# A two-layer decoder trunk on 8 cores: LayerNorm squares of later tiles from hook 3 on, SiLU one unit behind VectorE, merge gates projected two units ahead, and w_out's sums and roots a unit back

## The edit

1. Two more buffers for squares, `sqx`, used by the LayerNorm's squares alone (a ring of five with the three `sq`). In `LN_PLAN` the squares of tile 1 are taken one a hook from hook 3 on instead of from hook 7; TensorE's sums of a chunk come two hooks after its square, and not before the unit behind the previous tile's variance (`sum_hook`). In group 1 tile 1's mean and variance move from hook 16 to 13 and tile 2's from 23 to 22.
2. ScalarE takes a chunk's SiLU one hook behind VectorE (`applied(G, h - 1)`).
3. TensorE projects the merge gates two units ahead (`AHEAD`); ScalarE takes the first gate's tanh before the merge units and each next one behind the hook.
4. In w_out tile 1's sums of squares go one unit further back, and ScalarE takes a tile's root after the first square of the next tile (tile 1) or after its third (tile 2). VectorE's first norm chunk of a tile moves from d = 2 to d = 3.

```diff
-LN_PLAN = {2: ((0, 8, 5, 6, 1), (7, 2, 12, 14, 1)),
+LN_PLAN = {2: ((0, 8, 5, 6, 1), (3, 1, 12, 14, 1)),
...
+def sum_hook(G, t, c):
+
+    before = LN_PLAN[G.nt][t.idx - 1][2]
+    return max(square_hook(G, t, c) + 2, before + 1)
...
-                        if u == square_hook(G, t2, c) + 1:
+                        if u == sum_hook(G, t2, c):
                             ln_sum(c, t2)
...
+            merges = merge_units(G)
+            for d, t in merges[:AHEAD]:
+                merge_gate(d, t)
+            for u, (d, t) in enumerate(merges):
+                i = (g, l, d, t.idx)
+                wc = weight("wco", g, l, d // 2)
                 b = take(("wco",) + i)
                 pe.wait_ge(S["cso"], (g, l, t.idx, NCH - 1))
                 dense(b, wc, d % 2, K.cs, t, "wco", i)
                 freed[b] = (S["gam"], i)
+                for d2, t2 in merges[u + AHEAD:u + AHEAD + 1]:
+                    merge_gate(d2, t2)
...
-                while len(pend) > (0 if t.idx < 2 else 3):
+                while len(pend) > (0, 1, 3)[t.idx]:
                     norm_sum(*pend.pop(0))
...
-        i = len(sqs)
-        if i >= 3:
-            act.wait_ge(*sqs[i - 3])
+        ring = K.sq if sig == "sq" else K.sq + K.sqx
+        i = turn[sig] % len(ring)
+        turn[sig] += 1
+        if i in sqs:
+            act.wait_ge(*sqs[i])
...
-                while hook[1] < min(applied(G, h), NCH * G.nt):
+                while hook[1] < min(applied(G, h - 1), NCH * G.nt):
                     ln_apply(hook[1])
...
-            for d, t in merge_units(G):
-                gate("ga", "c", "sgc", "gat", (g, l, d, t.idx), t.n, half=True)
+            merges = [(g, l, d, t.idx) for d, t in merge_units(G)]
+            gate("ga", "c", "sgc", "gat", merges[0], G.tiles[0].n, half=True)
+            for u in range(len(merges)):
                 ln_work()
+                for i in merges[u + 1:u + 2]:
+                    gate("ga", "c", "sgc", "gat", i, G.tiles[i[3]].n, half=True)
             for d, t in by_tile(G):
                 act.wait_ge(S["xo"], (g, l, d, t.idx))
                 square_x("n2", G, l, d, t)
-                if d == NCH - 1:
-                    root("n2", G, l, t)
+                if d == (0 if t.idx == 1 else 2) and t.idx > 0:
+                    root("n2", G, l, G.tiles[t.idx - 1])
+            root("n2", G, l, G.tiles[-1])
...
-                    for c in {2: (0,), 3: (1, 2), 4: (3,), 5: (4, 5), 6: (6,), 7: (7,)}.get(d, ()):
+                    for c in {3: (0,), 4: (1, 2), 5: (3, 4), 6: (5, 6), 7: (7,)}.get(d, ()):
```

More of the change, by code:

```diff
@@ L172, in __init__ @@
             self.spool = one.enter_context(nc.sbuf_tensor("spool", [128, NCH, NSEQ * 15], BF16))
+            self.sqx = [one.enter_context(nc.sbuf_tensor(f"sqx{i}", [128, 512], BF16)) for i in range(2)]
         self.act = sb("act", [128, NF, MAXT])
@@ L343, in down_units @@
     return [(d, t) for d in range(n) for t in G.tiles] + [(d, t) for t in G.tiles for d in range(n, NCH)]
-LN_PLAN = {2: ((0, 8, 5, 6, 1), (7, 2, 12, 14, 1)),
-           3: ((0, 8, 5, 6, 1), (7, 1, 16, 17, 1), (18, 2, 23, 25, 2))}
+LN_PLAN = {2: ((0, 8, 5, 6, 1), (3, 1, 12, 14, 1)),
+           3: ((0, 8, 5, 6, 1), (3, 1, 13, 14, 1), (15, 2, 22, 24, 2))}
+AHEAD = 2
 def ab_hook(G, t):
@@ L513, in ln_sum @@
                 pe.wait_ge(S["lsq"], i)
-                nc.tensor.matmul(K.bank[7][:, 0:t.n], lhsT=K.onesD[:, :], rhs=K.sq[sq_slot(K, ("ln",) + i)][:, 0:t.n],
+                nc.tensor.matmul(K.bank[7][:, 0:t.n], lhsT=K.onesD[:, :], rhs=(K.sq + K.sqx)[sq_slot(K, ("ln",) + i)][:, 0:t.n],
                                  start=(c == 0), stop=(c == NCH - 1)).then_inc(S["ls"].hit(i), 1)
@@ L559, in pe_program, with merge_gate @@
                     for c in range(NCH):
-                        if u == square_hook(G, t2, c) + 1:
+                        if u == sum_hook(G, t2, c):
                             ln_sum(c, t2)
-            for u, (d, t) in enumerate(merge_units(G), len(mix_units(G))):
+            def merge_gate(d, t):
                 i = (g, l, d, t.idx)
-                wg, wc = weight("ga", g, l, d // 2), weight("wco", g, l, d // 2)
+                wg = weight("ga", g, l, d // 2)
                 b = take(("ga",) + i)
@@ L573, in pe_program @@
                 freed[b] = (S["gam"], i)
+                for d2, t2 in merges[u + AHEAD:u + AHEAD + 1]:
+                    merge_gate(d2, t2)
                 for t2 in G.tiles[1:]:
                     for c in range(NCH):
-                        if u == square_hook(G, t2, c) + 1:
+                        if u + len(mix_units(G)) == sum_hook(G, t2, c):
                             ln_sum(c, t2)
@@ L681, in act_program @@
     nc, act, S, bk = K.nc, K.act_e, K.s, K.bk
-    sqs, sgs, accs, accgs, gls, rss = [], [], [], [], [], []
+    sgs, accs, accgs, gls, rss = [], [], [], [], []
+    sqs, turn = {}, {"sq": 0, "lsq": 0}
     def square(key, src, n, sig):
-        i = len(sqs)
-        if i >= 3:
-            act.wait_ge(*sqs[i - 3])
-        bk[("sq", key)] = i % 3
-        nc.scalar.activation(out=K.sq[i % 3][:, 0:n], in_=src, func=AF.Square).then_inc(S[sig].hit(key[1:] if sig == "lsq" else key), 1)
-        sqs.append((S["ls"], key[1:]) if sig == "lsq" else (S["zsq"], key))
+        ring = K.sq if sig == "sq" else K.sq + K.sqx
[3 more added lines that the diff above has]
+            act.wait_ge(*sqs[i])
+        bk[("sq", key)] = i
+        nc.scalar.activation(out=ring[i][:, 0:n], in_=src, func=AF.Square).then_inc(S[sig].hit(key[1:] if sig == "lsq" else key), 1)
+        sqs[i] = (S["ls"], key[1:]) if sig == "lsq" else (S["zsq"], key)
     def square_x(kind, G, l, c, t):
```

## The computation

```python
h = rmsnorm(x, norm1_g)
z = h @ w_in                                   # za, zg, zp, gate_a, gate_b
a = za * jax.nn.sigmoid(zg)
a, new_conv = causal_dwconv(a, prev_conv, conv_dw)      # width 31
a = layernorm(a + conv_b, ln_g, ln_b)
a = jax.nn.silu(a) @ w_conv_out
p, new_pool = multiscale_pool(zp, prev_pool, pos0)
p = per_group_linear(p, w_pool) * pool_scale
m = jax.nn.sigmoid(gate_a) * a + jax.nn.sigmoid(gate_b) * p
x = x + m @ w_out
h2 = rmsnorm(x, norm2_g)                       # then w_up, conv of width 3, GELU gate, w_down
```

## Where the time went without the edit

| what | value |
|---|---|
| median of 3 runs | 2235.64 us (2235.36 to 2236.56) |
| profiled execution, slowest core (core 5) | span 2232.4 us |
| what lies around the span (median less span) | 3.2 us |
| spans of the 8 cores | 2221.3 to 2232.4 us |
| mean granted TensorE clock, by core | 0.978 to 0.982 |
| busy: TensorE / VectorE / ScalarE / GpSimd | 2101.2 / 1267.6 / 899.3 / 392.0 us |
| matmuls | 13440 |
| stretch from first mix unit to feed-forward, group 0 layer 0 | 151.48 to 298.88 us |
| the same, group 1 layer 0 | 1174.53 to 1350.57 us |

### Profiler output for the unedited kernel

One profiled execution on the slowest core, in us unless ns is written; L12 is line 12 of the kernel. 1 busy time (PEld: TensorE's weight loads), 2 busy tenths in 40 slices (PEclk: granted clock), 3 DMA queues, 4 the chain that ended last, 5 costly groups with the idle time before them and its releaser, 6 DMA issues.

```text
span 2232.4 us, 39811 instructions; the slowest of 8 cores (2221.3 to 2232.4 us)
## 1 busy us (share of the span) xinstructions
PE 2101.2 (94%) x13440; PEld 1020.0 (46%) x13440; DVE 1267.6 (57%) x2360; ACT 899.3 (40%) x1775; POOL 392.0 (18%) x529
## 2 busy tenths in 40 slices
PE   5998999999998999998998899999989979999997
PEld 2343444444443444444554445555545534455553
DVE  3545477723635487734653648785156455588823
ACT  3235255512235255532335425553133362365511
POOL 1000024410000024410000003442000000044410
PEclk9998999999998999999999999999999989999998
DMA  7743434434643444455885334333377533333334
GB/s 148 179 100 64 76 66 82 78 69 98 164 101 57 76 76 76 74 144 99 205 194 125 69 59 76 58 59 76 70 152 161 126 57 58 57 58 64 67 72 98
DMA packets 81318, 211.44 MB, mean 95 GB/s; under 512 B 16256, under 2 KB 31360, under 8 KB 80768
## 3 DMA queue, kind: packets, MB, share of 16 engines
q0 software_dynamic: 38880, 133.71, 34.0%
q1 hardware_dynamic: 36352, 64.03, 11.0%
q10 hardware_dynamic: 5888, 11.16, 1.7%
HBM read 284.79 MB, written 16.78 MB: 135 GB/s over the span
## 4 chain that ended last, share of the span: by engine, by line
PE 83%; DVE 5%; ACT 4%; issue 4%; DMA 2%; ACTq 1%; DVEq 0%; SPq 0%; POOL 0%; POOLq 0%
PE bank L600 30%; PE bank L429 29%; PE bank L647 14%; PE bank L500 6%; PE bank L460 2%; PE bank L418 2%; ACT sg L720 1%; DMA shift<-aext 1%; ACTq L676 1%; DVE wsum L1189 1%; PE bank L514 1%; DVE sg L1212 1%; DVE f L1189 1%; ACT sq L689 1%; ACT L833 1%
## 5 line engine op out<-in xcount | busy, mean ns | idle before, releaser
L600 PE MATMUL bank<-h,wslot 128*128 128x512 bf16 x2816 | 616.1, 379 | 3.9 <-DVE x L1231 2.7
L429 PE MATMUL bank<-h,wslot 128*128 128x510 bf16 (+1 forms) x2992 | 602.6, 355 | 17.0 <-DVE aext L1026 7.9
L600 PEld LDWEIGHTS bank<-h,wslot 128*128 128x128 bf16 x2816 | 271.3, 98 | 327.1 <-issue 5.8
L429 PEld LDWEIGHTS bank<-h,wslot 128*128 128x128 bf16 x2992 | 274.6, 99 | 319.0 <-issue 52.7
L1255 DVE SCALAR_TENSOR_TENSOR accg<-bank,fw,accg 128x510 f32<-128x510 f32 (+1 forms) x440 | 293.7, 667 | 102.1 <-ACT accg L901 102.0
L647 PE MATMUL bank<-act,wslot 128*128 128x510 bf16 (+1 forms) x1760 | 336.8, 348 | 0.0
L1340 POOL TENSOR_TENSOR act<-acc,gl 128x510 bf16<-128x510 f32 (+1 forms) x220 | 246.1, 1119 | 397.7 <-ACT gl L883 350.2
L1255 DVE SCALAR_TENSOR_TENSOR acc<-bank,fw,acc 128x510 f32<-128x510 f32 (+1 forms) x440 | 292.6, 665 | 11.8 <-ACT acc L901 11.4
L720 ACT ACTIVATE sg<-bank 128x510 f32<-128x510 f32 (+1 forms) x240 | 126.0, 532 | 315.7 <-PE bank L429 211.6
L689 ACT ACTIVATE sq<-x 128x510 bf16<-128x510 f32 (+1 forms) x184 | 99.8, 560 | 361.9 <-DVE x L1277 259.4
L647 PEld LDWEIGHTS bank<-act,wslot 128*128 128x128 bf16 x1760 | 160.7, 98 | 159.7
(11 more groups left out here) (93 smaller groups left out, 1590.0 us busy)
## 6 DMA issues: line engine op xcount, KB each, us to landing
wslot<-w_up POOLq DMA_DIRECT2D x88, 512.0 KB, 6.4
wslot<-w_in POOLq DMA_DIRECT2D x80, 512.0 KB, 7.1
shift<-aext SPq DMA_DIRECT2D x240, 105.1 KB, 3.1
wslot<-w_down POOLq DMA_DIRECT2D x32, 512.0 KB, 6.4
shift<-aext SPq DMA_DIRECT2D x240, 65.6 KB, 2.8
wslot<-w_conv_out POOLq DMA_DIRECT2D x16, 512.0 KB, 7.4
wslot<-w_out POOLq DMA_DIRECT2D x16, 512.0 KB, 7.2
wslot<-w_down POOLq DMA_DIRECT2D x16, 384.0 KB, 8.9
```

What stands on the lines that cost most here:

```text
L429: ins = nc.tensor.matmul(K.bank[b][:, 0:t.n], lhsT=w[:, kc, 128 * cc:128 * (cc + 1)], rhs=src[:, kc, t.lo:t.lo + t.n], start=(kc == 0), st ...
L600: return nc.tensor.matmul(K.bank[b][:, 0:2 + t.n if one else 10 * NWIN], lhsT=w[:, kc, 128 * cc:128 * (cc + 1)], rhs=rhs, start=(kc == 0), ...
```

## A guess before measuring

TensorE, on the chain for 83% of the span, was taken to be bound by its waits and the lower clock behind them. Removed 81.2 us less new 15.0 gives 66.2 net, from 2235.6 to 2169 us; range 2158 to 2194.

## Measured

The kernel now needs 3.1% less time.

The changed kernel takes 2167.74 us, median of four runs; in the same call the kernel before took 2235.50. The ratio is 0.9688, 95% interval 0.9676 to 0.9701. The forecast was 2169, range 2158 to 2194.

What follows compares the result with a forecast made beforehand.

Steps and rivals of the forecast that it cites:

- all 8 waits of 32.4 us: LayerNorm sums on TensorE waiting for ScalarE's squares: all go because squares now stand ahead of Ln, Exp and SiLU.
- rival 3: The waits only move, since VectorE's chain decides and not ScalarE's order: 2232 to 2236 us; chance 0.03.
- 9.9, 6.8 and 1.3: TensorE's waits for SiLU, a gate's tanh and VectorE, in us; all go with SiLU's lag and gates two ahead.
- The walk: Both engines timed from tile 0's variance: in group 0 no wait, 1.5 us to spare at two places.
- w_out: Tile 1's first square behind tile 0's root: four waits of 1.89 us go, 7.6 us, plus 0.17 latency each.
- The subtraction: Tile 1's first sum waits for the bank VectorE's subtraction frees: new wait of 0.7 us in each of four passes.
- pm of unit 14: Group 1, unit 17's projection waits for its bank: new wait of 4.1 us plus 1.7 lower clock, both passes.
- End of merge: Last wco before w_out has one wco less before its use: new wait 0 to 0.5 us, taken as 0.3.
- Rival 2: The new pm wait comes in group 0 too, both tiles, both passes: 23 us more, 2192 us; chance 0.12.
- Rival 4: Slower: ga's weights come late, needed two units earlier; 93 us more, 2262 us; chance 0.05.
- The clock term: TensorE's lower clock behind waits: 11.0 us saved in group 0, 6.8 in group 1, less 1.7 per group 1 pass.
- Rival 1: A ScalarE table switch costs its load's 1.28 us a second time: 9.6 us more, 2179 us; chance 0.07.

Runs made afterwards that it cites:

- squares_alone: The kernel before with only the squares' new hooks, two further buffers and sums two hooks later; 2227.0 us, ratio 0.9966 to the kernel before.
- silu_same_hook: The changed kernel, but ScalarE takes a chunk's SiLU in the hook in which VectorE makes it; 2225.3 us, ratio 0.9964 to the kernel before.
- gates_one_ahead: The changed kernel with the merge gates projected one unit ahead instead of two; 2163.9 us, ratio 0.9688 to the kernel before.

## Afterwards

### Why the prediction was right, and where it was wrong

The total held (69.8 us saved, 66.2 forecast); the step that gave the squares from hook 3 on "all 8 waits of 32.4 us" did not. The total could hold because it does not ask which part takes which line, as long as all parts go in together. That it came so near is in part luck: the stretches fell by 71.1 us, 4.9 more than forecast, and the rest of the span was 2.9 longer in this profile. The squares' new place alone frees 8.5 us; the lag alone takes 21.5 of the 32.4 us and most of the other lines. The error is one of booking: the earlier trace rows names the instruction that came last, and the text gave each line to the part that moves that instruction. But the square, the gate and, through the gate, pm stand behind the same SiLU; four lines had one cause. The text had seen it in the part on why they wait ("they only stand behind its SiLU in ScalarE's order") and had set the hook between chunk and SiLU against rival 3, yet the sum gave the lag, together with the gates ahead, only 9.9, 6.8 and 1.3. A reader who had kept the squares' edit and dropped the lag on the strength of that sum would have lost 59 of 71 us. Rival 3, "the waits only move", is nearly what squares_alone and silu_same_hook do: they save 8.5 and 11.9 us of stretches.

*Gates two ahead.* The sum counted them with the waits for cs. The walk had 1.5 us to spare at the first wco of group 0; in the changed kernel tile 0's last SiLU ends at 195.09 and wco starts at 196.35, 1.26 to spare, and with one gate fewer (1.72 us) the wait should be 0.46: it is 0.45 in each pass of group 0 of gates_one_ahead. The mechanism was there, its price was half a us a pass, not 9.9 us.

*w_out.* 8.3 us were counted, 9.2 to 10.1 measured. The line of the earlier trace rows's last wait, before and after (it holds waits of other stages too), has lost six waits, four of 1.8 to 1.9 us, which were counted, and two of 1.40 in group 1's tile 2, which were not:

```profile
PE bank L418 <- ACT sq L689: 31.6, 19, 10.0
```

```profile
PE bank L427 <- ACT sq L710: 21.8, 13, 9.7
```

"In group 1's tile 2 ... I leave the waits there as they are" missed twice: the 1.40 went, and the wait for x behind it grew from 1.34 to 2.29. Of the two together only 0.45 us a pass is saved. VectorE stands there for a root, ahead of the last x, before (1.99 us) as after (1.68); TensorE, no longer held by the 1.40, comes to it earlier:

```profile
1346.91 0.75 DVE L949 SCALAR_TENSOR_TENSOR h<-x,vecs,f 128x510 bf16<-128x510 f32 x1 [1.99 <-ACT f L710]
```

```profile
1295.18 0.75 DVE L974 SCALAR_TENSOR_TENSOR h<-x,vecs,f 128x510 bf16<-128x510 f32 x1 [1.68 <-ACT f L731]
```

*What is late next.* The subtraction: four waits of 0.61 us (0.7 forecast), shown to stand behind that one square. pm of unit 14: 3.58 us (4.1), twice, in group 1 alone; the low clock behind it 1.7 in layer 0 and less in layer 1 (1.7). End of merge 0.15 (0.3). Rival 2 did not come: in group 0 unit 6's pm, the first of its pair, ran from 175.46 for 0.68 us, to 176.14, and unit 9's wp came at 177.84, 1.7 to spare (1.5 forecast). Rival 4 did not: w_in's loads still land in 7.5 us, and no wait for ga's weights appeared.

*Clock.* Standing still fell by 49.4 us over the four stretches (length less TensorE's busy time, from 66.3 to 16.9) against 51.8 forecast; TensorE's busy time fell by 21.7 against 14.4. The clock term was the mis-sized one: in group 1 I took 2 x 1.7 for each pass and gave 1.7 back, 1.7 net, while busy time there fell by 4.0 (layer 0) and 5.6 (layer 1) net. The 1.7 was read off one projection, and the lower clock ran on behind it: before, the unit behind the wait of 4.35 us takes 4.66 us with its pair of sums (1202.46 to 1207.12), a like one 2.58 (1214.38 to 1216.96), 2.1 lost.

*Rival 1, a second 1.28 us at each table switch.* ScalarE in the changed kernel:

```profile
172.39 0.63 ACT L857 ACTIVATE lnA<-f 128x510 f32<-128x510 f32 x1
173.04 1.28 ACT L741 ACT_TABLE_LOAD   x1
174.34 0.60 ACT L741 ACTIVATE sg<-bank 128x510 f32<-128x510 f32 x1
```

Exp ends at 173.02, the load runs to 174.32, the gate starts at 174.34: a switch costs 1.3 us in all. The Trainium skill (ScalarE: Activation LUTs, section What ACT_TABLE_LOAD costs) states 1283 ns and about 1380 ns of drain; the first figure agrees, the second does not appear at this switch.

### What to carry to other kernels

When several lines of a wait list end on one in-order engine, look up what stands ahead of the named instructions there before sharing the waits out among edits: a common ancestor takes them all, and the edits that move the named instructions only move the wait. Two engines at under half load can hold up a third if each waits in turn for the other; one unit of lag between them in one engine's order is the cheap cure to try first. Test the parts alone as well as left out: here the squares' place is worth 8.5 us without the lag and nothing that the runs can tell beside it.

### What was not expected of the hardware

A stand of 3.58 us cost up to 1.7 us of lower clock behind it, half its own length again, and 21.7 of the 71.1 us that the stretches lost were clock and not waiting. But the length of a stand does not settle what it costs. The wait for x of 2.29 us comes twice in the changed kernel, in layer 0 and layer 1, with the same 16 matmuls behind it:

```profile
1297.95 3.61 PE L618 MATMUL bank<-h,wslot 128*128 128x512 bf16 x16 [2.29 <-DVE x L1256]
```

```profile
1869.51 5.30 PE L618 MATMUL bank<-h,wslot 128*128 128x512 bf16 x16 [2.29 <-DVE x L1256]
```

The granted clock is 1.00 behind the first and 0.68 behind the second, 1.7 us lost. When the same kernel was profiled again, the 16 matmuls took 3.6 us both times. So 1.7 us here is chance, and single differences of that size between kernels show nothing.
